# Prompt attention: another order of TensorE's steps, negative logits with their minimum, and other places for the third group's loads

## The edit

On TensorE a step now does the weighted sum of n-1 first, then for each half the scores of n+1 and the transposes of n. VectorE's instruction scales by the negative factor and takes the minimum, which goes straight to `stats`; the negation and the tile `top` go, and with them the semaphore `stat_put`. ScalarE's exponential has scale -1 and waits for each of the four logits of a half by itself. The third group's `v` and `q` are asked for right behind the second group's loads, its `k` still after the first group's last weighted sum. Bodies that are only indented differently are left out here.

```diff
-            def load_group(g):
-                load_by_residue(q_sb[g], t["q_d"], g)
-                if g == 1:
-                    load_by_residue(k_sb[g], t["k_T"], g)
-                else:
-                    load_k(g, 0, SEQ, qk_in[g])
-                v = t["v_out"][g, 0:SEQ]
-                if g == 1:
-                    for j in range(4):
-                        sp.dma_start(v_sb[g][:, j::4, :], v[512 * j:512 * (j + 1)].rearrange("(p i) n -> p i n", i=4)).then_inc(v_in[g], 16)
-                else:
-                    sp.dma_start(v_sb[g][:, :, :], v.rearrange("(p b) n -> p b n", b=NBLK)).then_inc(v_in[g], 16)
+            def load_group1():
+                load_by_residue(q_sb[1], t["q_d"], 1)
+                load_by_residue(k_sb[1], t["k_T"], 1)
+                v = t["v_out"][1, 0:SEQ]
+                for j in range(4):
+                    sp.dma_start(v_sb[1][:, j::4, :], v[512 * j:512 * (j + 1)].rearrange("(p i) n -> p i n", i=4)).then_inc(v_in[1], 16)
+
+            def load_v2():
+                sp.dma_start(v_sb[2][:, :, :], t["v_out"][2, 0:SEQ].rearrange("(p b) n -> p b n", b=NBLK)).then_inc(v_in[2], 16)
+
+            def load_q2():
+
+                sp.wait_ge(s_full[1], HEAD // P // 2)
+                sp.wait_ge(g_last, 32)
+                load_by_residue(q_sb[2], t["q_d"], 2)
...
-            load_group(1)
+            load_group1()
+            load_v2()
+            load_q2()
...
-                    sp.wait_ge(g_last, 32)
                     sp.wait_ge(o_full, PAIRS)
-                    load_group(2)
+                    load_k(2, 0, SEQ, qk_in[2])
...
-            def score(x):
+            def score(x, p):
...
-                for p in range(NP_):
-                    if x.n:
-                        pe.wait_ge(s_read[p], 4 * x.n)
...
-                    last.then_inc(s_full[p], 1)
+                if x.n:
+                    pe.wait_ge(s_read[p], 4 * x.n)
...
+                last.then_inc(s_full[p], 1)
...
-            def transpose(x):
-                if x.n == 0:
...
-                for p in range(NP_):
-                    pe.wait_ge(exp_done[p], 4 * (x.n + 1))
...
+            def transpose(x, p):
+                if x.n == 0 and p == 0:
+                    pe.wait_ge(const_in, 16)
+                pe.wait_ge(exp_done[p], 4 * (x.n + 1))
...
             def step(nxt, now, prev):
-                if nxt:
-                    score(nxt)
                 if prev:
                     weigh(prev)
-                if now:
-                    transpose(now)
+                for p in range(NP_):
+                    if nxt:
+                        score(nxt, p)
+                    if now:
+                        transpose(now, p)
             schedule(step)
...
                     dve.wait_ge(s_full[p], x.n + 1)
-                    if x.n:
-                        dve.wait_ge(stat_put, 2 * (x.n - 1) + p + 1)
                     dve.memset(turnstile[:, p:p + 1], 0.0)
                     for e, y in enumerate(x.units):
                         for h in range(2):
                             n, at = P * y.kb, 2 * P * e
                             dve.tensor_tensor_reduce(out=probs[:, x.n % 2, p, e, h, 0:n], in0=ps_s[p][h][:, at:at + n],
-                                                     in1=bias[x.g][:, 2 * p + h, 2 * P - n:], scale=DH ** -0.5, scalar=-3.0e38, op0=ALU.add,
-                                                     op1=ALU.max, accum_out=top[:, p, e, h:h + 1]).then_inc(s_read[p], 1)
-                    dve.wait_ge(s_read[p], 4 * (x.n + 1))
-                    dve.tensor_scalar(stats[:, x.g, x.b:x.b + 2, 2 * p:2 * p + 2], top[:, p], -1.0, None, ALU.mult).then_inc(stat_put, 1)
+                                                     in1=bias[x.g][:, 2 * p + h, 2 * P - n:], scale=-DH ** -0.5, scalar=3.0e38, op0=ALU.add,
+                                                     op1=ALU.min, accum_out=stats[:, x.g, y.b, 2 * p + h:2 * p + h + 1]).then_inc(s_read[p], 1)
...
-                    act.wait_ge(stat_put, 2 * x.n + p + 1)
                     for e, y in enumerate(x.units):
                         for h in range(2):
                             head = 2 * p + h
                             own = probs[:, x.n % 2, p, e, h, 0:P * y.kb]
-                            act.activation(own, own, ACT.Exp, bias=stats[:, x.g, y.b, head:head + 1],
+                            act.wait_ge(s_read[p], 4 * x.n + 2 * e + h + 1)
+                            act.activation(own, own, ACT.Exp, scale=-1.0, bias=stats[:, x.g, y.b, head:head + 1],
                                            accum_out=stats[:, x.g, y.b:y.b + 1, HPG + head]).then_inc(exp_done[p], 1)
```

More of the change, by code:

```diff
@@ L1142, in attend_prompt @@
         probs_T = [sb("probs_T", [P, NP_, 4, P]), first["turned"]]
-        top = sb("top", [P, NP_, 2, 2])
         turnstile = sb("turnstile", [P, NP_])
@@ L1151, in attend_prompt @@
         v_in = [sem("v_in0")] + qk_in[1:]
-        stat_put = sem("stat_put")
         o_full, o_read = sem("o_full"), sem("o_read")
@@ L1320, in store_stats @@
             def store_stats(g):
-                sp.wait_ge(stat_put, (g + 1) * NBLK)
                 for p in range(NP_):
@@ L1352, in _ @@
                                            DH ** -0.5, None, ALU.mult).then_inc(late["put"], 1)
-            pool.wait_ge(stat_put, 2 * NBLK)
             for p in range(NP_):
@@ L1369, in score @@
                     pe.wait_ge(qk_in[x.g], (128 + 64, 80 + 16)[x.g - 1])
-                for p in range(NP_):
-                    if x.n:
-                        pe.wait_ge(s_read[p], 4 * x.n)
-                    for e, y in enumerate(x.units):
-                        q, k = (first["q"], first["k"]) if y.in_head else (q_sb[y.g], k_sb[y.g])
-                        for h in range(2):
[L1376 to L1380, removed]
-                    last.then_inc(s_full[p], 1)
@@ L1383, in transpose @@
-            def transpose(x):
-                if x.n == 0:
-                    pe.wait_ge(const_in, 16)
-                for p in range(NP_):
-                    pe.wait_ge(exp_done[p], 4 * (x.n + 1))
[L1388 to L1396, removed]
+                if x.n:
+                    pe.wait_ge(s_read[p], 4 * x.n)
@@ new lines, in score @@
+                for e, y in enumerate(x.units):
+                    q, k = (first["q"], first["k"]) if y.in_head else (q_sb[y.g], k_sb[y.g])
+                    for h in range(2):
+                        half = slice(DH * h, DH * (h + 1))
+                        out = ps_s[p][h][:, 2 * P * e:2 * P * e + P * y.kb]
+                        if y.g == 2:
+                            out = out.rearrange("p (s m) -> p s m", s=SEQ // PT)
+                        last = pe.matmul(out, y.packed(q[half, p], 0), y.keys(k[half, p], y.kb - 1), start=True, stop=True)
@@ new lines, in score @@
+                last.then_inc(s_full[p], 1)
[3 more added lines that the diff above has]
+                pe.wait_ge(exp_done[p], 4 * (x.n + 1))
+                for c, blocks in enumerate(x.chunks):
+                    m = turn_no(x, p, c)
+                    if m >= 3:
+                        r, k = turn_of[m - 3]
+                        pe.wait_ge(t_read[r], k + 1)
+                    for i, (e, back) in enumerate(blocks):
+                        for h in range(2):
+                            last = pe.transpose(ps_t[m % 3][:, 2 * i + h, :], probs[:, x.n % 2, p, e, h, P * back:P * (back + 1)], ident[:, :])
+                    last.then_inc(t_full[p], 1)
```

## The program it belongs to

```python
def dilated_group_prompt(q, k, v, dilation, slopes):   # S = 2048 tokens, head dim 64
    qs = to_sub(q)                                     # tokens by residue, blocks of 128
    kk, vv = with_prev(to_sub(k)), with_prev(to_sub(v))  # the block and the one before it
    s = jnp.einsum('brnqhd,brnkhd->brnhqk', qs, kk) * (dh ** -0.5)
    s = s - slopes[:, None, None] * (steps * dilation)
    s = jnp.where(valid[:, None], s, -jnp.inf)
    m = s.max(-1, keepdims=True)
    p = jnp.exp(s - m)
    den = p.sum(-1, keepdims=True)
    p, lse = p / den, (m + jnp.log(den))[..., 0]
    o = jnp.einsum('brnhqk,brnkhd->brnqhd', p, vv)
```

## The kernel as it stood

| | |
|---|---|
| time, median of 3 runs | 2372.61 us |
| the profiled execution's own time, its span | 2376.29 us, 2374.5 us |
| busy over the span: PE, DVE, ACT, POOL | 95%, 69%, 49%, 16% |
| start of this stage's first and last result copy | 1401.5 us, 1512.4 us |
| in 1387 to 1507 us: busy time of DVE, of ACT in its 120 us | 106.7 us, 105.5 us |
| waits in 1385 to 1512 us: ACT for the negated maxima | 14.6 us, 19 times |
| waits there: PE (and its weight loads) for the result copy | 3.7 us (5.1 us), 7 times each |
| waits there for a transfer | none listed |

### Profiler output for the unedited kernel

How to read it: one execution, slowest core, us unless ns; L and a number is a source line. 1 busy time by engine, 2 the same in 40 slices (tenths; PEclk the granted TensorE clock), 3 DMA queues, 4 the chain that set the end, 5 groups by cost and what they waited for, 6 DMA issues and landing times. The chain is left out here.

```text
span 2374.5 us, 45041 instructions
## 1 busy us (share of the span) xinstructions
PE 2260.8 (95%) x16842; PEld 2028.3 (85%) x16842; DVE 1631.9 (69%) x4008; ACT 1169.0 (49%) x2457; POOL 374.4 (16%) x627
## 2 busy tenths in 40 slices
PE   5999999999999999999999989979998899999998
PEld 2778788888899999999999978658887689999786
DVE  5877776554363676776655558668986877778797
ACT  4444444444431554444444468647776533333554
POOL 0010100000111111110000001123321035445100
PEclk8999999999999999999999999979999699999999
DMA  7232323333532233223333367975565656666663
GB/s 272 98 116 98 116 98 116 107 107 96 203 103 77 92 110 115 92 98 112 112 110 95 109 257 233 343 220 163 149 179 183 197 174 212 195 205 232 197 210 124
DMA packets 256970, 363.56 MB, mean 153 GB/s; under 512 B 55655, under 2 KB 191439, under 8 KB 252273
## 3 DMA queue, kind: packets, MB, share of 16 engines
q1 hardware_dynamic: 197408, 224.24, 30.6%
q0 software_dynamic: 36496, 124.94, 13.7%
q10 hardware_dynamic: 22848, 11.50, 1.8%
HBM read 246.94 MB, written 113.68 MB: 152 GB/s over the span
## 5 line engine op out<-in xcount | busy, mean ns | idle before, releaser
L328 PE MATMUL ps_f<-m_lo,w_hi 128*128 128x272 f32 (+1 forms) x2436 | 787.8, 323 | 12.4 <-DVE m_lo L656 5.6
L328 PE MATMUL ps_f<-m_hi,w_lo 128*128 128x272 f32 (+1 forms) x2436 | 785.9, 323 | 0.0
L328 PE MATMUL ps_f<-m_hi,w_hi 128*128 128x272 f32 (+1 forms) x2436 | 784.5, 322 | 0.0
L328 PEld LDWEIGHTS ps_f<-m_lo,w_hi 128*128 128x128 f32 x2436 | 459.4, 189 | 52.7 <-issue 16.4
L328 PEld LDWEIGHTS ps_f<-m_hi,w_hi 128*128 128x128 f32 x2436 | 458.7, 188 | 32.2
L328 PEld LDWEIGHTS ps_f<-m_hi,w_lo 128*128 128x128 f32 x2436 | 459.2, 189 | 31.6
L720 DVE TENSOR_TENSOR stage<-partial,ps_f 128x512 f32<-128x512 f32 (+2 forms) x348 | 183.5, 544 | 303.6 <-PE ps_f L328 293.8
L461 ACT ACTIVATE partial<-ps_f 128x272 f32<-128x272 f32 (+1 forms) x348 | 161.1, 463 | 369.7 <-PE ps_f L328 368.7
L423 ACT ACTIVATE w_hi<-w_raw 128x512 fp32r<-128x512 f32 x348 | 213.0, 626 | 190.3 <-PE ps_f L328 110.6
L627 DVE TENSOR_TENSOR w_lo<-w_raw,w_hi 128x512 fp32r<-128x512 f32 x348 | 239.1, 688 | 83.0 <-ACT w_hi L423 79.0
L746 DVE SCALAR_TENSOR_TENSOR conv<-stage,side,conv 128x1024 f32<-128x1024 f32 x108 | 138.3, 1281 | 8.2 <-ACT conv L477 6.9
(11 more groups left out here) (772 smaller groups left out, 4686.9 us busy)
## 6 DMA issues: line engine op xcount, KB each, us to landing
w_raw<-in_w_feat SPq DMA_DIRECT2D x58, 1024.0 KB, 5.8
gates<-scratch_g_d SPq DMA_DIRECT2D x56, 256.0 KB, 3.3
m_rows<-scratch_parts_d SPq DMA_DIRECT2D x16, 768.0 KB, 4.7
z_f<-scratch_z_d ACTq DMA_DIRECT2D x13, 768.0 KB, 6.7
scratch_conv_d<-conv POOLq DMA_DIRECT2D x18, 544.0 KB, 3.0
scratch_conv_d<-conv POOLq DMA_DIRECT2D x18, 512.0 KB, 2.9
kc<-in_k_cache SPq DMA_DIRECT2D x8, 1152.0 KB, 12.0
vc<-in_v_cache POOLq DMA_DIRECT2D x8, 1152.0 KB, 11.1
```

What stands on the lines that cost most here:

```text
L328: last = pe.matmul(out[:, 0:n], l[:, cols], r, start=start and k == 0 and nth == 0, stop=k == KH - 1 and nth == 2, skip_group_check=not start)
```

## Forecast, written ahead of the run

TensorE set the stage's pace before; after, a series loop through VectorE's result copy, weighted sum and scores would. Group losses of 20, 25 and 14 us make 59, of which 3 or 4 may be absorbed: 2428 us, range 2405 to 2445.

## Measured

Slower: a run takes 3.4% more time than it did.

The kernel after takes 2455.27 us (median of 4 runs, 2453.47 to 2458.89), the kernel before 2371.71 us (now the median of 4 runs, 2369.97 to 2377.48): the ratio is 1.0344, with a 95% interval of 1.0327 to 1.0362, so 83.6 us slower. The profiled executions have spans of 2374.5 us before and 2452.9 us after, 78.4 us apart.

A forecast was written before the change was run, and what follows sets the result against it.

The forecast's parts named there:

- The loop: In the changed stage: weighted sum waits for VectorE's result copy, scores and VectorE's next logits behind it; 8.5 us, 2.65 more.
- full pair: Two blocks that both have a block before them; 5.85 us from score to score before, forecast 8.5 us after.
- ScalarE's own loop: In the changed stage: eight exponentials, two copies, a quarter of the weighted sum, scores; 7.3 us, not the limit.
- The sum over the groups: Losses over the changed stage's three groups of block pairs: 20, 25 and 14 us, together 59 us.
- What follows the stage: The code behind the changed stage, which may absorb 3 or 4 us of the loss.
- What was said to save nothing: VectorE's negation (0.15 us per half), ScalarE's 1.2 us sooner start, third group's loads: none sets the pace.
- The way to the other side: Result copy lands before the weighted sum asks, TensorE stays full, some 8 us back: 2365 us; 4% for over 0.3% faster.

## Looking back

### Why the prediction was wrong in size

**The cause and its number.** The kernel became 83.6 us slower (2371.71 to 2455.27, 3.4%) because of TensorE's new order of steps. With the old order alone put back the kernel took 2367.95 us, 0.9984 of the kernel before. With both halves' scores and transposes together but the sum still first it took 2419.13 us, so, counted from 2367.95 us, the sum's place costs 51 us and the interleaved halves 36; both figures hold a share of the clock's. Seen by mechanism, the loss has two parts. The weighted sum ahead of the scores closes a loop through VectorE: 50.3 us in the stage, by a kernel whose gaps on TensorE were filled with repeated transposes (176.1 us for the stage, against 125.8 before, the clock granted at 0.99). And the gaps that this loop leaves on TensorE lower its clock, granted at 0.86 over the stage after (0.98 before): 21.9 us more in the stage (198.0 against 176.1), and 32.1 us in the whole time (2455.27 against 2423.18). Of the last figure, some 10 us lie outside the stage. Of these, 4.2 us lie ahead of it, in code that is the same, and 3.7 us in the first steps behind it, where 20 us show a clock of 0.80 in the kernel after and of 1.00 in the filled one. Whether the change causes these was not settled; each rests on one profiled execution, and the other profiled kernels start the stage at 1385.8 to 1388.2 us, the kernel after at 1390.2.

**The loop: right, and at its size.** The prediction forecast a round of 8.5 us for a full pair, made of VectorE's logits of both halves with a gap between them, its copies, the weighted sum that waits for the result copy, and the scores behind it. The trace has 8.49 us, with the gap at 0.63 us (forecast 0.7) and VectorE idle for 3.14 us. With VectorE's result copy moved to the front of its step, the round fell to 7.88 us and the time to 2414.93 us, so that copy did stand in the loop. What was left was not the 7.3 us forecast for ScalarE's own loop: TensorE's last transposes waited 1.59 us in each such round for VectorE's first copy of the transposes, with the sum and the scores behind them. VectorE takes its instructions in the order written: the weighted sum had long been done when its result copy started at 1446.15 us, behind eight logits and two copies. The Trainium skill, page "TensorE: Matmul & The Clock Gate", section "Architectural detail: the array is 16× 32×32, not 1× 128×128", says that VectorE's and ScalarE's queues are strictly first in, first out; the trace agrees.

**The sum over the groups: somewhat too large.** Forecast were losses of 20, 25 and 14 us for the three groups. With TensorE's gaps filled, so at the full clock, they cost 20.6, 19.3 and 8.3 us, and the lead-in before the first result copy 2.2 us more. The second group was over-sized: from its first result copy to its last a pair took 7.7 us on average (5.3 before) and not 8.4. Its rounds alternate between 8.38 and 7.75 us, as half of its pairs have one block less, and its last two, which already make logits of the third group, take 7.1 and 6.5. The third was over-sized because its last two pairs have no next logits, and take 3.4 and 2.5 us instead of 5.5. What follows the stage was forecast to absorb 3 or 4 us; 2.6 us came off there.

**The step that failed: the clock was left out.** The prediction added waits only, and took every duration from rows at the full clock. It did not ask what TensorE's idle time does to TensorE. A full pair after has 1.59 us of waiting for VectorE's first copy and 0.54 us for the result copy, where TensorE was all but full before. In 1400 to 1440 us the clock is then granted at 0.89 and 0.86, where before it was 1.00, and rounds take 10.1 us instead of 8.5: a quarter of the weighted sum takes 0.86 us instead of 0.47, a half's scores 1.84 instead of 1.13, and both stand in the loop. From result copy to result copy, 13 of the stage's 23 intervals are 1.4 to 1.7 us longer than in the kernel with TensorE's gaps filled, two more are 0.7 and 0.6 us longer, and the other eight are equal within 0.01 us. The forecast of 2428 us (2405 to 2445) was short by this term, which it put at nothing without a reason: without it, with TensorE's gaps filled, the kernel takes 2423.18 us. The Trainium skill, page "TensorE: Matmul & The Clock Gate", section "A second HAM failure mode: psum-queue depth-cycling", tells of a kernel in which short idles between groups of matmuls make the clock go back and forth between its two levels and lose throughput; this trace agrees, with gaps of 1.6 and 0.5 us in a round of 8.5.

**What was said to save nothing: nearly right.** The negation on VectorE, the exponentials' sooner start and the third group's sooner loads were forecast not to set the pace. Alone, without the new order, they bring the kernel to 0.9984 of before (0.9970 to 0.9999), about 3 us, with the stage 5.2 us shorter: 1.3 us ahead of the first result copy, 1.9 in the second group and 1.9 in the third. No wait for a transfer is listed in the stage, before or after.

**The way to the other side.** The way to a faster kernel, 2365 us, was that the result copy lands before the weighted sum asks for it, and TensorE stays full. In the kernel after, TensorE waited for the result copy in every group, 20 times in all, for 23.8 us, where before it was 7 times and 3.7 us.

### What to carry to other kernels

In a pipeline over engines that each take their work in order, follow one round: what an engine does first in a step must not wait for what another does last in the step before, if that other engine then waits for work behind it. Here one weighted sum moved ahead of the scores made a round of 5.85 us into one of 8.5. And where a change leaves TensorE idle for part of each round, price TensorE's own work on the loop at the lower clock as well: that was 22 of the 72 us lost in the stage here, and up to 32 of the 84 in the whole time.

### What the runs showed of the hardware

More work made the kernel faster. With 1.3 us of repeated transposes added to each pair on TensorE (half of that in five of the 24), the time fell from 2455.27 to 2423.18 us, as the granted clock over the stage rose from 0.86 to 0.99. And a saving in the loop can come back a second time through the clock. Making both halves' scores together, ahead of both halves' transposes, took 0.7 us out of a full round, some 10 us by the sum; the stage became 21.9 us shorter, with the granted clock at 0.91, and the whole time 36 us. Moving VectorE's result copy to the front of its step took 0.6 us out of a full round; the stage became 31.6 us shorter, with the clock at 0.97, and the whole time 40 us.
